# Reordered HGRN step, later mean squares and a split first load in a hybrid linear-attention trunk on eight cores

### What does this kernel compute?

```python
def chunk(q, k, v, g, S):            # per head, chunks of tokens
    b = cumsum(g)
    o = (q * exp(b)) @ S + tril((q * exp(b)) @ (k * exp(-b)).T) @ v
    S = exp(b[-1]) * (S + (k * exp(-b)).T @ v)

# GLA:  g = log_sigmoid(ga @ w_lr + bias) / 16
# HGRN: f = lb + (1 - lb) * sigmoid(hf); g = log(f); k = (1 - lb) * sigmoid(-hf); q = silu(hq)
o = o * rsqrt(mean(o * o) + eps) * norm_g * silu(r)          # both branches
y = (sigmoid(mg_a) * (o_a @ w_a) + sigmoid(mg_b) * (o_b @ w_b)) @ w_out
out = layernorm(alpha * x + y)
```

### Which lines change?

*Start.* The first x block is loaded in four pieces with a semaphore each, and PE takes them pair by pair, with groups of matmuls of zeros (`pe_zeros`) before, between and after. wga, wlr and the samples' x are loaded by SP in full precision into fin and P and copied by DVE. The other x loads are issued after POOL's constants. The state loads move behind the key transposes of steps 0 and 1. In step 1 PE takes the product and update of step 0 first.

*GLA.* `act_gla_gate` squares step p's output between the Ln and the Exp of the next step's gate. The readout follows k, the s_kb product follows both halves of v, keT goes ahead of the readout's copy.

*HGRN.* PE: f, f, v, v, q, q, r, r, with the update after the first q and both outputs last; `pe_ssq` is done two steps after its own. ACT: tanh, then all Ln and Exp, then SiLU and squares. DVE: v and scans first, then states and results, keT, and the decode work last. POOL: G for step s - 2, the decayed states, QI and last S0b. SP: transposes ahead of the state stores, except at b = 1.

*Merge.* The mean square of step 30 goes between the first product and item 0, update and state sums go ahead of the readout, step 31's G and result move to items 5 and 6, and the weight loads fw 2 and 3 behind the decayed states.

```diff
     def sp_program(e):
+
+        e.dma_start(out=fin[:, 128:256], in_=wga_d).then_inc(ld_wga.s, ld_wga.up(by=16))
+        e.dma_start(out=P[0:16, 0:2, :].rearrange("p c t -> p (c t)"), in_=wlr_d).then_inc(ld_wlr.s, ld_wlr.up(by=16))
         e.dma_start(out=negb[:], in_=bgl_d).then_inc(ld_c.s, ld_c.up(by=16))
+        e.dma_start(out=fin[:, 0:128], in_=xs_d).then_inc(ld_x[4].s, ld_x[4].up(by=16))
         e.dma_start(out=lbp[:], in_=lbp_d).then_inc(ld_lbp.s, ld_lbp.up(by=16))
         e.dma_start(out=gcol[:], in_=ng_d).then_inc(ld_gc.s, ld_gc.up(by=16))
-
-        e.wait_ge(fill_done.s, fill_done.at("v", 0, 0))
-        for k in range(2):
-            sp_load(e, k)
         for s in range(34):
             if s < 16:
                 sp_keys(e, steps[s], 0)
...
             if s == 1:
+
+                for k in range(2):
+                    sp_load(e, k)
                 sp_rows(e, 0)
...
-        e.wait_ge(ld_x[0].s, ld_x[0].at())
-        e.wait_ge(ld_wga.s, ld_wga.at())
-        pe_ga(e, 0)
-        e.wait_ge(ld_wlr.s, ld_wlr.at())
+
+        e.wait_ge(const_dve.s, const_dve.at("zero"))
+        pe_zeros(e, 14)
+        bank = pe_bank(e, ("ga", 0), ga_act, 0)
+        e.wait_ge(const_dve.s, const_dve.at("wga"))
+        for c in range(8):
+            if c % 2 == 0:
+                e.wait_ge(ld_x0[c // 2].s, ld_x0[c // 2].at())
+            mm = e.matmul(bank[0:16, :], lhsT=wga[:, c, :], rhs=xT[:, c, 0:BLK], start=(c == 0), stop=(c == 7))
...
+    def pe_zeros(e, n):
+        for _ in range(n):
+            e.matmul(X[:, 0:512], lhsT=ATb[0][:, 0, :], rhs=ATb[0][:].rearrange("p c t -> p (c t)"), start=True,
+                     stop=True)
...
     def pe_hgrn(e, st, p):
         s = st.s
         pe_fm(e, st, "f", 0)
         pe_fm(e, st, "f", 1)
         pe_mm1(e, p, 0)
-        pe_fm(e, st, "q", 0)
+        if s > 16:
+            pe_ssq(e, steps[s - 2])
+        pe_v(e, st, 0)
         if p.nh == 2:
             pe_mm1(e, p, 1)
+        if s % 4 == 3:
+            pe_sample_ssq(e, (s - 7) // 4)
+        pe_v(e, st, 1)
         pe_early(e, s)
-        pe_update(e, p, 0)
+        pe_fm(e, st, "q", 0)
+        for h in range(p.nh):
+            pe_update(e, p, h)
         pe_fm(e, st, "q", 1)
-        if p.nh == 2:
-            pe_update(e, p, 1)
         pe_fm(e, st, "r", 0)
-        pe_output(e, p, 0)
+        pe_mid(e, s)
         pe_fm(e, st, "r", 1)
-        pe_mid(e, s)
-        if p.nh == 2:
-            pe_output(e, p, 1)
-        pe_v(e, st, 0)
         pe_late(e, s)
-        pe_v(e, st, 1)
-        pe_ssq(e, p)
+        for h in range(p.nh):
+            pe_output(e, p, h)
...
                 if k == 0 and i < 2:
                     pe_mm1(e, p, i)
+                    if i == 0:
+                        pe_ssq(e, steps[30])
...
         e.activation(out=g[i][:], in_=g[i][:], func=AF.Ln, scale=1.0, bias=one_t[:]).then_inc(
             gate_act.s, gate_act.up(s, 0, "ln"))
+
+        if p is not None:
+            act_squares(e, p)
         e.wait_ge(scan_dve.s, scan_dve.at(s, 0))
...
-                dve_on(e, pp, 0)
+                dve_v(e, st, 0)
                 if p.nh == 2:
                     dve_masked(e, p, 1)
+                dve_scan(e, st, 0)
+                dve_v(e, st, 1)
+                dve_scan(e, st, 1)
                 dve_early(e, s)
-                for h in range(p.nh):
-                    dve_state(e, p, h)
-                dve_on(e, pp, 1)
-                dve_mid(e, s)
-                dve_small(e, s)
-                dve_scan(e, st, 0)
-                dve_v(e, st, 0)
-                dve_scan(e, st, 1)
-                dve_late(e, s)
-                dve_v(e, st, 1)
...
+                dve_small(e, s)
+                dve_mid(e, s)
+                dve_late(e, s)
```

More of the change, by code:

```diff
@@ L219, in build_program @@
     ld_x = [sig(f"ld_x{b}") for b in range(5)]
+    ld_x0 = [sig(f"ld_x0_{j}") for j in range(4)]
     ld_w = [[sig(f"ld_w{i}_{j}") for j in range(4)] for i in range(2)]
@@ L270, in sp_program @@
                 sp_keys(e, steps[s], 0)
+            elif s < 32 and s % 4 != 1:
+                for h in range(2):
+                    sp_keys(e, steps[s], h)
             if s == 1:
+                for k in range(2):
+                    sp_load(e, k)
                 sp_rows(e, 0)
@@ L280, in sp_program @@
                 st_S0[sl].s, st_S0[sl].up(k, by=16))
+            if 16 <= s < 32 and s % 4 == 1:
+                for h in range(2):
+                    sp_keys(e, steps[s], h)
             if k + 1 < 32:
@@ L361, in pool_program @@
     def pool_program(e):
[L362 to L365, removed]
+        for j in range(4):
+            e.dma_start(out=xT[:, 2 * j:2 * j + 2, 0:BLK],
+                        in_=xb_d[0, :, j * 1024:(j + 1) * 1024].rearrange("p (c t) -> p c t", c=2)).then_inc(
+                ld_x0[j].s, ld_x0[j].up(by=16))
         for j in (1, 0, 2):
             pool_weights(e, 0, j)
[L368 to L372, removed]
         e.memset(ident_f[:], 1.0).then_inc(const_pool.s, const_pool.up("i1"))
@@ L385, in pool_program @@
         e.memset(msk[:, :, 0:1], 0.0).then_inc(const_pool.s, const_pool.up("msk"))
+        for b in range(1, 4):
+            e.dma_start(out=xT[:, :, b * BLK:(b + 1) * BLK],
+                        in_=xb_d[b].rearrange("p (c t) -> p c t", c=8)).then_inc(ld_x[b].s, ld_x[b].up(by=16))
         pool_ebl(e, steps[0], 0)
@@ L541, in pe_gla @@
             pe_ga(e, st.b + 1)
-        if p is not None:
+        if s > 1:
             pe_update(e, p, 0)
@@ L545, in pe_gla @@
         if s == 0:
[L546 removed]
+            e.wait_ge(s_dve.s, s_dve.at("xs"))
             pe_ga(e, 4)
@@ L900, in act_program @@
                         gate_act.s, gate_act.up(s, h, "tanh"))
-                for h in range(2):
-                    e.wait_ge(fill_done.s, fill_done.at("q", s, h))
-                    e.activation(out=sq[h][:], in_=bank_of["q", s, h], func=AF.Silu).then_inc(
-                        silu_act.s, silu_act.up(s, "q", h))
-                act_silu_r(e, st, 0)
-                if not p.gla:
-                    act_square(e, p, 0)
-                act_silu_r(e, st, 1)
-                act_sample_first(e, s)
+                if s % 4 == 1:
+                    act_sample_first(e, s)
+                if s > 16:
+                    act_rstd_ln(e, steps[s - 2])
                 for h in range(2):
@@ L1075, in act_merge @@
         e.wait_ge(qe_pool.s, qe_pool.at(31, 1))
+        act_rstd(e, steps[30])
         for k, (dc, b) in enumerate(items):
@@ L1249, in dve_small @@
     def dve_small(e, s):
+        if s % 4 == 3 and s >= 7:
+            dve_sample_on(e, (s - 7) // 4)
         if s % 4 != 1:
@@ L1323, in dve_merge @@
         dve_masked(e, p, 1)
-        dve_readout(e, 29)
         for h in range(2):
             dve_state(e, p, h)
-            dve_on(e, steps[30], h)
+        dve_readout(e, 29)
+        for j in range(2):
+            dve_on(e, steps[30], j)
         dve_update(e, 30)
```

162 lines of the change are left out of this document (103 added, 59 removed).

### What does the profiler show before the change?

One profiled execution on the slowest core, in us unless ns is written; L12 is line 12 of the kernel. 1 busy time (PEld: TensorE's weight loads), 2 busy tenths in 40 slices (PEclk: granted clock), 3 DMA queues, 4 the chain that ended last, 5 costly groups with the idle time before them and its releaser, 6 DMA issues.

```text
span 944.2 us, 17777 instructions; the slowest of 8 cores (934.0 to 944.2 us)
## 1 busy us (share of the span) xinstructions
PE 821.7 (87%) x5661; PEld 473.4 (50%) x5716; DVE 489.0 (52%) x954; ACT 467.0 (49%) x752; POOL 367.6 (39%) x365
## 2 busy tenths in 40 slices
PE   3678998989989998988998898867999999999981
PEld 1335655555655654655554465534555555554430
DVE  1226566665655777767676766762222111223864
ACT  2345555565563777667677656634211111113864
POOL 4013443433344455554565454452122211111654
PEclk9979999998999999999999999998999999999996
DMA  9951532632633342541534353260143500202565
GB/s 122 176 75 57 125 100 74 132 93 74 148 99 96 107 101 68 116 93 56 127 82 113 67 120 79 78 151 24 47 90 60 108 11 1 90 1 90 157 179 206
DMA packets 53177, 89.57 MB, mean 95 GB/s; under 512 B 30448, under 2 KB 35776, under 8 KB 51936
## 3 DMA queue, kind: packets, MB, share of 16 engines
q1 hardware_dynamic: 42384, 59.00, 21.0%
q0 software_dynamic: 10704, 29.44, 19.0%
HBM read 85.18 MB, written 26.28 MB: 118 GB/s over the span
## 4 chain that ended last, share of the span: by engine, by line
PE 64%; DMA 11%; ACT 8%; issue 7%; DVE 7%; POOL 2%; SPq 1%; POOLq 0%; DVEq 0%; ACTq 0%
PE R L841 23%; PE R L625 23%; PE R L637 8%; DMA y<-xt 5%; DMA kd<-keT 3%; DMA xT<-xs 2%; DVE g L1218 2%; PE X L667 2%; ACT L883 1%; DVE P L1212 1%; PE R L651 1%; PE O L682 1%; PE R L742 1%; DVE S L1291 1%; DMA vrow<-s_v 1%
## 5 line engine op out<-in xcount | busy, mean ns | idle before, releaser
L625 PE MATMUL R<-xT,wu 128*128 128x512 bf16 x1263 | 304.3, 387 | 2.1 <-DVE QI L1175 0.8
L625 PEld LDWEIGHTS R<-xT,wu 128*128 128x128 bf16 x1280 | 123.2, 99 | 135.9 <-issue 11.1
L841 PE MATMUL R<-xT,wu 128*128 128x413 bf16 (+1 forms) x640 | 120.9, 342 | 6.3 <-DVE m L1344 4.0
L637 PE MATMUL R<-wu,xT 128*128 128x256 bf16 x1024 | 121.7, 275 | 1.4
L841 PE MATMUL R<-onT,wu 128*128 128x413 bf16 (+1 forms) x640 | 120.2, 341 | 0.0
L482 POOL TENSOR_TENSOR Sbf<-P,EbL 128x512 bf16<-128x512 f32 x64 | 65.8, 1037 | 136.4 <-DVE P L1212 136.4
L435 POOL TENSOR_TENSOR mT<-m,thb 128x413 bf16<-128x413 f32 (+1 forms) x40 | 42.2, 1056 | 173.0 <-DVE thb L1348 173.0
L637 PEld LDWEIGHTS R<-wu,xT 128*128 128x128 bf16 x1024 | 97.4, 98 | 17.4 <-issue 5.4
L458 POOL TENSOR_TENSOR G<-G,rst 128x512 f32<-128x512 f32 x64 | 80.0, 1271 | 49.5 <-ACT rst L1012 47.8
L1344 DVE SCALAR_TENSOR_TENSOR m<-tha,R 128x413 f32<-128x413 bf16 (+1 forms) x40 | 23.4, 585 | 139.6 <-PE R L841 135.8
L970 ACT ACTIVATE G<-R 128x512 f32<-128x512 f32 x64 | 38.2, 597 | 115.0 <-PE R L625 76.1
(11 more groups left out here) (142 smaller groups left out, 1120.2 us busy)
## 6 DMA issues: line engine op xcount, KB each, us to landing
S<-s SPq DMA_DIRECT2D x32, 512.0 KB, 3.8
s<-S SPq DMA_DIRECT2D x32, 512.0 KB, 2.7
wu<-wh POOLq DMA_DIRECT2D x16, 512.0 KB, 6.0
wu<-fw POOLq DMA_DIRECT2D x8, 1024.0 KB, 9.4
xt<-xtok SPq DMA_DIRECT2D x16, 512.0 KB, 4.5
y<-xt SPq DMA_DIRECT2D x16, 512.0 KB, 5.0
wu<-wg POOLq DMA_DIRECT2D x12, 512.0 KB, 12.1
xT<-xb POOLq DMA_DIRECT2D x4, 1024.0 KB, 30.3
```

Source lines behind the costliest of these rows:

```text
L625: mm = e.matmul(bank, lhsT=wu[st.slot][:, col:col + 128], rhs=xT[:, c, st.t0:st.t0 + BLK], start=(c == 0), stop=(c == 7))
L637: mm = e.matmul(bank[:, j * 256:(j + 1) * 256], lhsT=xT[:, c, t0:t0 + 128], rhs=wu[st.slot][:, st.wv + c * 256:st.wv + (c + 1) * 256], sta ...
L841: mm = e.matmul(bank[:, 0:n], lhsT=w[:, w0 + c * 128:w0 + (c + 1) * 128], rhs=rhs, start=(c == 0), stop=(c == 7))
```

### What were the times without the change?

| what | us |
|---|---|
| median of 2 runs (953.24 to 954.91) | 954.07 |
| the profiled execution, its own time | 945.71 |
| its span, first to last instruction, core 0 (slowest) | 944.2 |
| spans of the eight cores | 934.0 to 944.2 |
| PE busy | 821.7 (87%) |
| DVE, ACT, POOL busy | 489.0, 467.0, 367.6 |

### What happened to the run time?

Change in run time: -4.6%.

The changed kernel takes 905.5 us (median; 902.4 the profiled execution, span 900.7) beside 957.8 for the kernel before on the same chip: ratio 0.954, 95% interval 0.949 to 0.960. (The medians include executions in which some cores showed a lower granted clock; the ratios compare the others alone, so 905.5 / 957.8 is not 0.954.) I had said 894, range 876 to 922. The total lies in the range; the terms for HGRN and for the merge are far off.

The account below looks back on a forecast made before the run. PE was taken to bound everything up to 860 us, its idle time and lowered clock being recoverable. Start 17 + GLA 22 + HGRN 11 + merge 9 = 59 of 944.2: span 885, times 1.0105 a median of 894 us, range 876 to 922.

Parts of the forecast that it names:

- rival (a): HGRN: POOL is first in every step, so HGRN gives 2 or less; total gain 50, 904 us; chance 0.15.
- the value of 11 for an even tie: HGRN: gain taken between 17 and 2, as POOL's product and DVE's second scan become ready together; bounds -2 to 21.
- The price that I set on POOL first, 15: HGRN: if POOL's product goes first, 0.95 lost a step after the slack, 15 over sixteen steps, leaving 2 gained.
- the 75.7 worked out: HGRN: forecast length of a four-step unit, 72.1 + 0.8 + 1.8 + 1.0, against 79.5 before.
- a unit exceeds 80: HGRN: sign of being wrong; units of four steps were forecast at 75 to 79 in the trace after.
- the 3.39 stays between 0 and 3: Merge: PE's 3.39 wait for rows from s_v becomes 0 to 3, the state store still meeting the fw loads.
- the 9: Merge: total gain forecast from shorter waits, a moved DVE chain and a partly recovered clock; bounds 4 to 12.
- 13.2 against 17: Start: forecast gain of 17, from a sum of 15.5 plus slow matmuls behind the 7 us wait; bounds 8 to 20.
- the other sign of being wrong: Start: the forecast would be wrong if PE still waited for kd, the transposed keys, in step 1.
- the 3.1 + 1 for the first x: Start: gain of 3.1 from loading the first x in four pieces and 1 from its beginning earlier.
- Rival (b): Start: kd transposes wait for the x loads anyway, landing at 37 or later; start gives 8, 904 us; chance 0.1.
- the 3 that I gave back for small waits: GLA: 3 taken off the gain for waits of tenths on conv and banks, leaving 22.

Follow-up runs that it names:

- G after scan: Changed kernel, but in HGRN steps from the second on POOL begins both G products only after DVE's second scan: 886.2 us, ratio 0.937 to 0.940.
- three together: Changed kernel with G behind the second scan, last sample's rows ahead of the store, and state update ahead of the output product (b = 3): 866.5 us, 0.913 to 0.922.

### Why was the prediction right or wrong, point by point?

**HGRN: rival (a), not the forecast.** The step that failed is the value of 11 for an even tie. It went to POOL in all 15 steps, and 3.2 came instead of 11. The price that I set on POOL first, 15, was also low. "G after scan" gives 19.0 by medians and 19.9 on the profiled cores: 12.9 of idle, and 7.0 of busy time at the lowered clock, which the sum left out. With the tie broken a unit takes about 75 from tanh to tanh (74.5 to 76.1 over the cores), near the 75.7 worked out. The wait is where I put it, at a bank of the second SiLU of q, only at the outer product in front of the second r. That a unit exceeds 80 was named as a sign of being wrong, and it was one: 81.4 on the profiled core, 78.9 to 81.8 over the eight.

By the Trainium skill ("SBUF — State Buffer", "Who interferes with whom") the sum had 2 here, and 3.2 came. The trace agrees closely: beside each other the scan lost 1.10 and the two G 0.94 (3.43 against 2.49), almost the whole of the other's instruction each time.

**Merge: the step that failed is "the 3.39 stays between 0 and 3".** I saw that the store ahead of the rows meets the weight loads, and priced it at no more than before. The 3.39 was itself no good measure: only two of the eight cores before have that wait (3.2 and 3.4), and after all eight have it (7.7 to 10.0). Timeline of POOL and SP after:

```profile
582.46 1.12 POOL L478 DMA_DIRECT2D wu<-fw  x2
...
584.52 0.34 SPq L286 DMA_DIRECT2D s<-S  x1
...
585.88 0.58 SPq L356 DMA_DIRECT2D vrow<-s_v  x1
```

The loads left 7.0 ahead of the store before (621.7 and 628.7) and leave 2.1 ahead now, as POOL now does the decayed states Sbf and the last state fin first. Store and rows so share more of their way with the loads; the wait became 10.05 and brought a stretch at the lower clock (the mean granted clock of the stage is 0.85, where I had the 0.92 recovering). So -1.3 instead of 9, and the two edits that take rows and loads apart give 11.9. With them the opening is 28.6, 10.2 under the 38.8 before (medians), so the rest of the 9 was there. Of the other waits 3.70 fell to 1.22, as said, and 2.33 to 1.36, which I had put at 0.3.

**Start: 13.2 against 17** (10.7 by medians; the start of the profiled core before, 67.1, was longer than the median's 64.3). That the keys go ahead of S matters as said, but two terms of the sum were mis-sized. SP at these DMAs, before (two lines) and after (the last):

```profile
32.25 0.81 SPq L337 DMA_DIRECT2D S<-s  x2
33.16 1.90 SPq L333 DMA_TRANSPOSE kd<-keT  x1
...
23.48 1.47 SPq L339 DMA_TRANSPOSE kd<-keT  x1
```

Before, keT ended at 23.9 and its transpose left at 33.2, because SP stood until 32.2 at the wait for v in front of the S loads. So of the 17.0 by which the keys land earlier (51.3 to 34.3), 9.7 come from the issue and 7.3 from the shorter way. I had the issue at 21 and 8 for the way; it was 23.5 and 10.8. So PE still waited 2.16 for kd in step 1, the other sign of being wrong that I had named, and 0.74 for s_kb. The second term is the 3.1 + 1 for the first x: the fills of step 0 begin at 19.5 in both kernels (medians), so nothing of it came. On the profiled cores the last quarter of x lands at 14.5, where the whole block landed at 13.9 before, and the zeros in front of the fills hold them up by 1.15 (they save 2.2 in the fills). On the other side went a wait of 1.97 for the samples' x, which the sum did not hold.

Rival (b) was too dark about the keys: they land at 34.3, not 37. The Trainium skill ("DMA: Bandwidth & Descriptors", "Queues, rings and completion order") has each DMA engine go round its queues by packet. The trace agrees in the order: x blocks 2 and 3, issued 13 us or more ahead of the keys, landed behind them, at 37.8 and 44.5, but the keys took 10.8, four times their 2.6 of the undisturbed last step.

**GLA: 27.0 against 22, 1 above its bound.** The steps take 13.4 to 14.0, as said, and 15.4 to 15.8 where a sample's projection rides along. Idle fell by 22.1 to 2.6, where I had 17.6: the 3 that I gave back for small waits never came, and 1.5 more went. PE's busy time fell by 4.9 where I had 5. What I did not see is that the squares' place and the new order of PE each need the other.

The total stayed within the range in part by luck: 5 too little in GLA and 1.5 behind the opening stood against 4, 8 and 10 too much, so 59 came to 43.5. By the span the miss is 15.5; it is 11.5 by the median because the factor from span to median was 1.005 and not 1.0105. The 904 of rival (a) is nearer to 905.5, but (a) had the start at 17 and the merge at 9, so that is chance too.

### What carries over to other kernels?

Where two engines reach a shared resource at the same moment, don't forecast the mean of the two outcomes, as every step here fell the same way: put a wait on the side that has slack. Follow each small transfer that PE waits for through what is queued ahead of it and what large loads run beside it; a reorder on another engine (here GpSimd) can move a load onto it. Look for what a queue stands at, too: over half of the keys' delay was a semaphore wait that stood in front of other loads. A part that brings next to nothing alone may be half of the gain together with another, so undo parts as well as adding them.

### What did the runs show of the hardware that was not expected?

A tensor_tensor_scan (bf16 and f32 from SBUF) beside a GpSimd product of 128x512 took 2.32 instead of 1.22, and 1.21 to 1.23 in all 30 where they were kept apart. Rows of 2 KB beside two loads of 1 MB took 9 to 10.5 us on half of the cores; with a 512 KB store ahead of them in the queue as well, 12.9 to 15.1 passed on all eight until PE had them. Transposed keys took 2.6 undisturbed, 6.3 to 11.0 for the first of them beside x and weight loads, 13.4 to 18.1 with two state loads ahead as well. After the same wait of 2.19 at the opening of "three together" the next sixteen matmuls took 5.70 on three cores, 4.60 to 4.65 on two and 2.97 on three: the clock fell behind it on some cores and not on others, and where it fell furthest the wait of 2.19 cost another 2.7.
